# Two pairs of split-weight buffers and two more raw ones in a hybrid decoder step on eight cores

## The chip, the cores and the metric

The kernel runs on all eight cores of one Trainium2 chip, with the same program on each. The time is that of one execution in microseconds, taken from the slowest core. Each core has TensorE (PE, with its weight loads as PEld), VectorE (DVE), ScalarE (ACT), GpSimd (POOL) and SyncE (SP), which here issues the large transfers, and 16 DMA engines that carry them out.

## The reference

One layer of a hybrid decoder, for a prompt of 512 tokens and eight samples of one token, in fp32. What matters of it:

```
h = rms_norm(x)
z = h @ w_in                      # 2048 x 7168: q, k, v of the attention; q, f, i, g of the recurrence
o_att = differential attention (8 heads), then rms_norm
o_rnn = gated linear recurrence (8 heads, 128 x 128 state), rms_norm, * silu(g)
x = x + concat(o_att, o_rnn) @ w_out                             # 2048 x 2048
h = rms_norm(x)
g = h @ w_gate;  c = depthwise conv3(g) + conv_b                 # 2048 x 5632
x = x + (silu(c) * (h @ w_up)) @ w_down                          # 5632 x 2048
x = x + sigmoid(rms_norm(x) @ w_ple_gate) * (p @ w_ple_proj)     # 2048 x 2048, 256 x 2048
```

## The kernel before, in words

**Work of a core.** Each core owns 64 prompt tokens and two samples; with two tokens ahead of its own it carries M = 68 rows. Keys, values and the recurrence's state are made on every core from the whole prompt, so in the W_in part some weight groups meet 512 rows and others 68. From W_out on every product has 68 rows. Every core reads all weights.

**Chunks.** The weights come in 224 chunks of 512 rows by 512 columns (1 MB in fp32; the four of w_ple_proj are half as large). W_in is the first 56 (`C_OUT` = 56), W_out 16, gate and up 11 groups of 4 + 4, down 44, and the last part four times one half chunk (w_ple_proj) and four whole ones (w_ple_gate). The prediction numbers chunks from the first of W_out.

**One chunk's way.** SP loads it into a raw buffer. ScalarE copies it, rounded, into `w_hi` (`high`); VectorE subtracts that from the raw weights into `w_lo` (`low`); `w_hi` and `w_lo` together are a split pair. PE multiplies the hi and lo parts of the rows with `w_hi`, then the hi part with `w_lo` (`rows_chunk`), twelve matmuls of 512 columns for 68 rows. Each step tells the next by a count: `landed`, `hi_ready`, `lo_ready`, `w_used`.

**Rings.** `ring` gives each chunk, ahead of time, the raw buffer and the split pair that were used longest ago. `RAW_SLOTS` names the raw buffers and the chunk from which each may be used: three from the start, the others in the place of tiles of the attention and recurrence that are dead by then (`fb`, `fa`, six windows in the place of the split activations): 11 in all from chunk 6 of W_out. There are two split pairs, and a third from chunk 9 of W_out (`SPLIT_FROM`), in the place of the tiles `tok` (values, 2048 words per partition) and half of `kT` (attention weights).

**Order.** All orders are written out by hand, and every engine works its list in order. SP issues the chunks one by one (`weights`); before a chunk it waits until `w_lo` of the buffer's last chunk is made, or, at a buffer's first use, until what lay there is no longer needed. `AFTER` places the small tasks of PE, ScalarE and VectorE behind chunks: the task `av` of the second head group, which reads `tok` and `kT`, stands on PE behind chunk 3 of W_out. ScalarE makes `w_hi` of chunk x where PE has ended the chunk that last used its pair (`SPLIT_AT`). `x_mine` (the residual rows, 68 x 2048) and `p_mine` are loaded by SP between two chunks of W_out; VectorE adds W_out's product to `x_mine` after chunk 12 and the three behind it. At the start of the last part ScalarE takes a root for the norm, with table loads, and at the end of each of its groups VectorE makes two passes over the output tile `g_nat`.

Of the kernel before, what the change touches and what calls it, by code (L numbers as in the profile page):

```python
# [15 lines left out]
F32 = mybir.dt.float32  # L16
F32R = mybir.dt.float32r
# [6 lines left out]
P = 128  # L24
D = 2048
KT = D // P
# [32 lines left out]
COLS = 512  # L59
CK = 4  # L60
GH = COLS // P
NG = HEADS // GH
# [17 lines left out]
C_OUT = len(W_IN)  # L80
# [13 lines left out]
def end_of(name, g):  # L94

    return W_IN.index((name, g, IN_CHUNKS - 1))
# [27 lines left out]


RAW_SLOTS = [("kept", 0)] * 3 + [("fb", C_OUT - 5)] + [(f"window {i}", C_OUT - 3 + 3 * i) for i in (1, 2, 3) for _ in range(2)] + [("fa", C_OUT + 2)]
RAW_FROM = [c for _, c in RAW_SLOTS]
RAW_WHERE = [where for where, _ in RAW_SLOTS]
SPLIT_FROM = [0] * 2 + [C_OUT + 9]


def ring(first):

    out, last, uses = [], [None] * len(first), [0] * len(first)
    for c in range(C_END):
        s = min((s for s in range(len(first)) if first[s] <= c), key=lambda s: (-1 if last[s] is None else last[s], s))
        out.append((s, uses[s], last[s]))
        last[s], uses[s] = c, uses[s] + 1
    return out


RAW_RING, SPLIT_RING = ring(RAW_FROM), ring(SPLIT_FROM)

SPLIT_AT = {}
for _c in range(C_END):
    _slot, _, _last = SPLIT_RING[_c]
    _at = _last if _last is not None else max(SPLIT_FROM[_slot] - 3, -1)
    SPLIT_AT.setdefault(max(_at, *SPLIT_AT, -1) if SPLIT_AT else _at, []).append(_c)
# [143 lines left out]
def program(nc, a, o):  # L292
    ctx, mix_ctx, late_ctx, first_ctx = ExitStack(), ExitStack(), ExitStack(), ExitStack()
# [3 lines left out]
    def sb(name, shape, dt=F32, into=ctx):  # L297
        words[into] = words.get(into, 0) + int(np.prod(shape[1:]))
        return into.enter_context(nc.sbuf_tensor(name, shape, dt))
# [3 lines left out]
    def flag(name):  # L303
        if name not in S:
            S[name] = ctx.enter_context(nc.semaphore(name))
        return S[name]
# [11 lines left out]
    w_raw = [sb(f"w_raw{i}", [P, CK, COLS]) for i in range(RAW_WHERE.count("kept"))]  # L318
    w_hi = [sb(f"w_hi{i}", [P, CK, COLS], F32R) for i, c in enumerate(SPLIT_FROM) if c == 0]
    w_lo = [sb(f"w_lo{i}", [P, CK, COLS], F32R) for i, c in enumerate(SPLIT_FROM) if c == 0]  # L320

# [16 lines left out]
    fa = sb("fa", [P, GH, SEQ], F32, mix_ctx)  # L338
    fb = sb("fb", [P, GH, SEQ], F32, mix_ctx)
    at_tok = words[mix_ctx]  # L340
    tok = sb("tok", [P, TILES, COLS], F32, mix_ctx)
    kT = sb("kT", [P, HEADS, SEQ], F32, mix_ctx)
# [47 lines left out]
    def skip(to):  # L390

        sb(f"kept_to_{to}", [P, to - words[late_ctx]], F32, late_ctx)
# [9 lines left out]
    w_window = [sb(f"w_raw_window{i}", [P, CK, COLS], F32, late_ctx) for i in range(KT // CK - 1)]  # L402
# [10 lines left out]
    conv_smp = sb("conv_smp", [P, 2, FT, SLOTS], F32, late_ctx)  # L413

    skip(at_tok)
    more = [i for i, c in enumerate(SPLIT_FROM) if c]
    w_hi += [sb(f"w_hi{i}", [P, CK, COLS], F32R, late_ctx) for i in more]
    w_lo += [sb(f"w_lo{i}", [P, CK, COLS], F32R, late_ctx) for i in more]
    h2T_hi = sb("h2T_hi", [P, KT, M], F32R, late_ctx)
    h2T_lo = sb("h2T_lo", [P, KT, M], F32R, late_ctx)  # L420
    x_mine = sb("x_mine", [M, D], F32, late_ctx)
# [1 line left out]
    act_hi = sb("act_hi", [P, FT, M], F32R, late_ctx)  # L423
    act_lo = sb("act_lo", [P, FT, M], F32R, late_ctx)
    tap = sb("tap", [P, 2, CK, OWN], F32, late_ctx)
    w_raw += [fb[:, :, :]] + [w_window[x * (KT // CK - 1) + i] for i in range(KT // CK - 1) for x in range(2)] + [fa[:, :, :]]
    late_ctx.close()

    sb("before_xT", [P, at_tok], F32, first_ctx)
# [14 lines left out]

    landed = [flag(f"landed{i}") for i in range(len(RAW_FROM))]
    hi_ready, lo_ready, w_used = flag("hi_ready"), flag("lo_ready"), flag("w_used")
    bank_done = flag("bank_done")
    a_free = [flag(f"product{i}_free") for i in range(BANKS + 1)]
    b_full = flag("scratch_full")
    b_free = [flag(f"scratch{i}_free") for i in range(SCRATCH)]  # L450

    def raw(c):
        return w_raw[RAW_RING[c][0]]

    def parts(c):

        s = SPLIT_RING[c][0]
        return w_hi[s], w_lo[s]

    def flat(ap, c):  # L460
        return ap[:, 0:row_tiles(c), :].rearrange("p k n -> p (k n)")

    def task(*name):

        n = TASK_AT[name]
        return n % SCRATCH, n + 1
# [11 lines left out]
    def source(c):  # L478
        if c < C_OUT:
            return a["w_in"][c]  # L480
        if c < C_FFN:
            return a["w_out"][c - C_OUT]
        if c < C_DOWN:
            j, x = divmod(c - C_FFN, FFN_CHUNKS)
            return (a["w_gate"] if x < IN_CHUNKS else a["w_up"])[j * IN_CHUNKS + x % IN_CHUNKS]
        if c < C_PLE:
            return a["w_down"][c - C_DOWN]
        n, x = divmod(c - C_PLE, PLE_CHUNKS)
        return a["w_ple_proj"][n] if x == 0 else a["w_ple_gate"][n * IN_CHUNKS + x - 1]
# [5 lines left out]
    @block.sync  # L495
    def _(sync):
        def weights(c):

            s, use, last = RAW_RING[c]
            if last is not None:  # L500
                sync.wait_ge(lo_ready, last + 1)
            elif RAW_WHERE[s] == "fb":

                sync.wait_ge(b_full, task("or", NG - 1)[1])
                sync.wait_ge(flag("state_out"), 16 * STATE_DMAS * NG)
            elif RAW_WHERE[s] == "fa":

                sync.wait_ge(flag("rnn_mixed"), 1)
            elif RAW_WHERE[s] != "kept":

                sync.wait_ge(w_used, W_IN.index(("V", 1, int(RAW_WHERE[s][-1]) - 1)) + 1)
            if c == 0:
                h = CK * COLS // 2
                sync.dma_start(flat(raw(c), c)[:, 0:h], source(c)[:, 0:h]).then_inc(flag("first_half_in"), 16)
                columns_in(0, 1)
                sync.dma_start(flat(raw(c), c)[:, h:], source(c)[:, h:]).then_inc(landed[s], 16)
            else:
                sync.dma_start(flat(raw(c), c), source(c)).then_inc(landed[s], 16)

        def columns_in(kc, half=None):  # L520
            at, n, of = (kc * CK, CK, 0) if half is None else (kc * CK + half * CK // 2, CK // 2, half * CK // 2)
            name = f"xT_in{kc}" if half != 0 else "xT_half_in"
            sync.dma_start(xT[:, at:at + n, :].rearrange("p k t -> p (k t)"), a["xT"][kc][:, of * ROWS_T:(of + n) * ROWS_T]).then_inc(flag(name), 16)

        sync.dma_start(vecs[:, :], a["vecs"]).then_inc(flag("vecs_in"), 16)
        for c in range(C_END):
            if c == 0:
                columns_in(0, 0)
            elif c < IN_CHUNKS:
                columns_in(c)  # L530
            if c == end_of("K", 1):
                sync.dma_start(const[:, FEW:], a["consts"][:, FEW:]).then_inc(flag("more_const_in"), 16)
                sync.dma_start(conv_old[:, :, :, :].rearrange("p f s w -> p (f s w)"), a["conv_old"]).then_inc(flag("conv_old_in"), 16)
            if c == max(RAW_FROM) + 8:

                sync.wait_ge(w_used, C_OUT)
                sync.wait_ge(flag("rnn_mixed"), 1)
                sync.wait_ge(b_full, task("ap", NG - 1)[1])
                sync.dma_start(x_mine[:, :], a["x_mine"]).then_inc(flag("x_mine_in"), 16)
                sync.dma_start(p_mine[:, :], a["p_mine"]).then_inc(flag("p_in"), 16)  # L540
            weights(c)
        n = N_OUT - 1
        sync.wait_ge(flag("y_ready"), n + 1)
        sync.dma_start(o["y"][0:OWN, n * COLS:(n + 1) * COLS], g_nat[0:OWN, n % 2, :]).then_inc(flag("y_last_out"), 16)
        sync.dma_start(o["y"][OWN:M, n * COLS:(n + 1) * COLS], g_nat[OWN:M, n % 2, :]).then_inc(flag("y_last_out"), 16)
        sync.wait_ge(flag("y_last_out"), 32)
# [293 lines left out]
    def _(act):  # L840
# [11 lines left out]
        def func(out, in_, f, **kw):  # L852
            return nc.scalar.activation(out, in_, f, **kw)  # L853

        def high(c):

            s, use, _ = RAW_RING[c]
            act.wait_ge(landed[s], 16 * (use + 1))
            s, _, last = SPLIT_RING[c]
            if last is not None:  # L860
                act.wait_ge(w_used, last + 1)
            elif SPLIT_FROM[s]:

                act.wait_ge(b_full, task("av", 1)[1])
                act.wait_ge(flag("kv_out"), 16 * 4 * NG)
            func(flat(parts(c)[0], c), flat(raw(c), c), ACT.Copy).then_inc(hi_ready, 1)

        def inverse_root(at, n, width, n_rows, name):
# [32 lines left out]
        func(flat(parts(0)[0], 0)[:, h:], flat(raw(0), 0)[:, h:], ACT.Copy).then_inc(hi_ready, 1)  # L901
        columns_high(1)
        high(1)
        columns_high(2)

# [843 lines left out]
```

## Time and profile before

| what | value |
| --- | --- |
| runs | 1020.17, 1024.74 and 1115.37 us; median 1024.74 |
| profiled execution | 1018.87 us, span 1017.1 us on its slowest core |
| spans of the eight cores | 1013.3 to 1017.1 us |
| PE busy | 975.1 us (96%) |
| DVE, ACT, POOL busy | 673.9, 608.6, 173.5 us |
| data moved by DMA | 247.93 MB, mean 244 GB/s over the span |
| chain that ended last, by engine | PE 63%, DMA 24%, ACT 5%, DVE 4% |

Times in the profile are microseconds from the start of the span of one core, here the slowest, core 7. A busy PE is not PE at its peak, since the ends of matmuls are modelled and overlap; the distance between two matmuls' starts says more. The DMA share is the mean busy share of the core's 16 DMA engines.

### The profile page before, as it was taken

The page shows a single profiled execution, that of the slowest core. Times are in us where ns is not written, and L with a number is a line of the kernel's source. Part 1 is how long each engine was busy: PE and PEld are TensorE (multiplying, and loading weights), DVE is VectorE, ACT ScalarE, POOL GpSimd, SP SyncE. Part 2 cuts the span into 40 slices and gives each one's busy share as a digit, 9 for nine tenths or more (in the row PEclk, how much of TensorE's full clock was granted, in tenths as well). Part 3 has the DMA queues.
Part 4 walks back from the last instruction along what each step waited for, and adds up shares of the span by engine and source line. Part 5 has one row for each costly group of instructions (what it writes and reads, how often), then busy time and mean ns, then how long its engine had stood idle before and what let it go on. Part 6 is the DMA issues. An engine that isn't in the chain of part 4 may idle for free.

```text
span 1017.1 us, 11212 instructions; the slowest of 8 cores (1013.3 to 1017.1 us)
## 1 busy us (share of the span) xinstructions
PE 975.1 (96%) x4536; PEld 656.1 (65%) x4536; DVE 673.9 (66%) x603; ACT 608.6 (60%) x571; POOL 173.5 (17%) x141
## 2 busy tenths in 40 slices
PE   5999999999999999999999999999999998998897
PEld 4877767677776777778765566666555554555554
DVE  4847265577353673514279899988777777778777
ACT  4664473654423653233467887788777776666684
POOL 0100505100000000000200166654343320000000
PEclk9999999999999999999999999999999999999999
DMA  9636535544333344066999999999999999999992
GB/s 284 201 125 211 191 132 186 172 145 146 124 125 113 125 127 143 29 212 203 276 285 332 344 343 334 339 343 341 332 343 343 333 341 340 347 336 340 342 321 102
DMA packets 37403, 247.93 MB, mean 244 GB/s; under 512 B 5197, under 2 KB 5537, under 8 KB 8868
## 3 DMA queue, kind: packets, MB, share of 16 engines
q1 hardware_dynamic: 33784, 238.71, 69.7%
q0 software_dynamic: 3568, 8.51, 3.1%
q8 instruction: 36, 0.59, 0.2%
q14 instruction: 15, 0.12, 0.1%
HBM read 244.44 MB, written 2.81 MB: 243 GB/s over the span
## 4 chain that ended last, share of the span: by engine, by line
PE 63%; DMA 24%; ACT 5%; DVE 4%; issue 3%; SPq 0%; ACTq 0%; DVEq 0%
PE product L732 27%; PE product L733 9%; DMA w_raw_window<-in_w_down 9%; PE product L722 7%; PE product L718 7%; PE product L719 7%; DMA w_raw_window<-in_w_up 6%; ACT w_hi L853 3%; DVE w_lo L1161 3%; DMA w_raw<-in_w_down 3%; DMA w_raw_window<-in_w_gate 3%; DMA w_raw_window<-in_w_ple_gate 3%; PE scratch L551 1%; DMA w_raw<-in_w_in 1%; PE scratch L587 1%
## 5 line engine op out<-in xcount | busy, mean ns | idle before, releaser
L1161 DVE TENSOR_TENSOR w_lo<-w_raw,w_hi 128x2048 fp32r<-128x2048 f32 (+1 forms) x99 | 227.2, 2302 | 162.9 <-ACT w_hi L853 162.5
L853 ACT ACTIVATE w_hi<-w_raw 128x2048 fp32r<-128x2048 f32 (+1 forms) x100 | 187.5, 1879 | 158.8 <-PE product L732 76.8
L1161 DVE TENSOR_TENSOR w_lo<-w_raw_window,w_hi 128x2048 fp32r<-128x2048 f32 x92 | 213.2, 2325 | 58.5 <-ACT w_hi L853 58.4
L853 ACT ACTIVATE w_hi<-w_raw_window 128x2048 fp32r<-128x2048 f32 x92 | 174.7, 1905 | 61.8 <-DMA w_raw_window<-in_w_down 25.3
L732 PE MATMUL product<-w_hi,hT_hi 128*128 128x512 f32 x384 | 154.5, 402 | 12.2 <-ACT w_hi L853 12.2
L732 PE MATMUL product<-w_hi,hT_lo 128*128 128x512 f32 x384 | 152.1, 396 | 0.0
L718 PE MATMUL product<-w_hi,h2T_hi 128*68 128x512 f32 x352 | 139.6, 396 | 1.0 <-ACT w_hi L853 0.7
L719 PE MATMUL product<-w_hi,h2T_lo 128*68 128x512 f32 x352 | 138.6, 394 | 0.0
L722 PE MATMUL product<-w_lo,h2T_hi 128*68 128x512 f32 x352 | 96.5, 396 | 2.8 <-DVE w_lo L1161 2.6
L732 PEld LDWEIGHTS product<-w_hi,hT_hi 128*128 128x128 f32 x384 | 72.9, 190 | 34.8 <-ACT w_hi L853 12.6
L732 PE MATMUL product<-w_lo,hT_hi 128*128 128x512 f32 x384 | 93.2, 395 | 0.0
L732 PEld LDWEIGHTS product<-w_hi,hT_lo 128*128 128x128 f32 x384 | 72.9, 190 | 16.8 <-issue 0.5
L732 PEld LDWEIGHTS product<-w_lo,hT_hi 128*128 128x128 f32 x384 | 72.1, 188 | 17.1
L722 PEld LDWEIGHTS product<-w_lo,h2T_hi 128*68 128x68 f32 x352 | 47.2, 138 | 40.4 <-DVE w_lo L1161 11.5
L718 PEld LDWEIGHTS product<-w_hi,h2T_hi 128*68 128x68 f32 x352 | 48.7, 138 | 34.4 <-issue 3.1
L718 PE MATMUL product<-w_hi,act_hi 128*68 128x512 f32 x176 | 70.1, 398 | 0.4 <-ACT w_hi L853 0.3
L719 PE MATMUL product<-w_hi,act_lo 128*68 128x512 f32 x176 | 70.1, 398 | 0.0
L719 PEld LDWEIGHTS product<-w_hi,h2T_lo 128*68 128x68 f32 x352 | 48.7, 138 | 29.5
L1161 DVE TENSOR_TENSOR w_lo<-fb,w_hi 128x2048 fp32r<-128x2048 f32 (+1 forms) x17 | 38.7, 2278 | 28.8 <-ACT w_hi L853 28.7
L718 PE MATMUL product<-w_hi,mixT_hi 128*68 128x512 f32 x128 | 51.5, 402 | 2.6 <-ACT w_hi L853 2.6
L733 PE MATMUL product<-hT_hi,w_hi 128*128 128x512 f32 x128 | 52.4, 409 | 0.0
L733 PE MATMUL product<-hT_lo,w_hi 128*128 128x512 f32 x128 | 51.4, 402 | 0.0
(257 smaller groups left out, 1323.7 us busy)
## 6 DMA issues: line engine op xcount, KB each, us to landing
w_raw<-in_w_in SPq DMA_DIRECT2D x53, 1024.0 KB, 4.9
w_raw_window<-in_w_gate SPq DMA_DIRECT2D x24, 1024.0 KB, 23.8
w_raw_window<-in_w_up SPq DMA_DIRECT2D x24, 1024.0 KB, 25.0
w_raw_window<-in_w_down SPq DMA_DIRECT2D x24, 1024.0 KB, 29.7
w_raw<-in_w_gate SPq DMA_DIRECT2D x12, 1024.0 KB, 22.3
w_raw<-in_w_up SPq DMA_DIRECT2D x12, 1024.0 KB, 24.0
w_raw<-in_w_down SPq DMA_DIRECT2D x12, 1024.0 KB, 29.6
w_raw_window<-in_w_out SPq DMA_DIRECT2D x10, 1024.0 KB, 9.1
```

Of the source, the lines that this page charges most:

```text
L551: return pe.transpose(out, in_, ident[0:n, 0:n])
L587: mm = pe.matmul(bank[0:M, :], qT[half, n, :], kT[half, n, :], start=True, stop=True)
L718: pe.matmul(bank[0:M, :], hi[:, at + k, :], w_h[:, k, :], start=first and k == 0, stop=False)
L719: pe.matmul(bank[0:M, :], lo[:, at + k, :], w_h[:, k, :], start=False, stop=False)
L722: mm = pe.matmul(bank[0:M, :], hi[:, at + k, :], w_l[:, k, :], start=False, stop=last and k == n - 1)
L732: return pe.matmul(banks[b][:, :], x[:, part], ws[:, k, :], start=first, stop=stop)
L733: return pe.matmul(banks[b][:, :], ws[:, k, part], x, start=first, stop=stop)
L853: return nc.scalar.activation(out, in_, f, **kw)
L1161: dve.tensor_tensor(flat(lo, c), flat(raw(c), c), flat(hi, c).bitcast(F32), ALU.subtract).then_inc(lo_ready, 1)
```

## The change

The third split pair is given up. `SPLIT_FROM` has two entries, and the tiles `w_hi2` and `w_lo2` go; in their place stand two raw buffers, named `tok` and `kT`, for use from chunks 9 and 10 of W_out. Before its first load into either, SP waits until PE has ended `av` of the second head group and the keys and values have been written out. ScalarE waited for the same before its first use of the third pair, and no longer does. The loads of `x_mine` and `p_mine`, tied before to the last new buffer, now stand before chunk 15 of W_out (before: chunk 14).

```diff
 RAW_SLOTS = [("kept", 0)] * 3 + [("fb", C_OUT - 5)] + [(f"window {i}", C_OUT - 3 + 3 * i) for i in (1, 2, 3) for _ in range(2)] + [("fa", C_OUT + 2)]
+RAW_SLOTS += [(where, C_OUT + 9 + i) for i, where in enumerate(("tok", "kT"))]
-SPLIT_FROM = [0] * 2 + [C_OUT + 9]
+SPLIT_FROM = [0] * 2
...
-    more = [i for i, c in enumerate(SPLIT_FROM) if c]
-    w_hi += [sb(f"w_hi{i}", [P, CK, COLS], F32R, late_ctx) for i in more]
-    w_lo += [sb(f"w_lo{i}", [P, CK, COLS], F32R, late_ctx) for i in more]
+    w_tok = [sb(f"w_raw_{x}", [P, CK, COLS], F32, late_ctx) for x in ("tok", "kT")]
...
-    w_raw += [fb[:, :, :]] + [w_window[x * (KT // CK - 1) + i] for i in range(KT // CK - 1) for x in range(2)] + [fa[:, :, :]]
+    w_raw += [fb[:, :, :]] + [w_window[x * (KT // CK - 1) + i] for i in range(KT // CK - 1) for x in range(2)] + [fa[:, :, :]] + w_tok
...
+            elif RAW_WHERE[s] in ("tok", "kT"):
+
+                sync.wait_ge(b_full, task("av", NG - 1)[1])
+                sync.wait_ge(flag("kv_out"), 16 * 4 * NG)
...
-            if c == max(RAW_FROM) + 8:
+            if c == C_OUT + 15:
...
-            elif SPLIT_FROM[s]:
-
-                act.wait_ge(b_full, task("av", 1)[1])
-                act.wait_ge(flag("kv_out"), 16 * 4 * NG)
```

SP's list in the W_out part, from chunk 8 on. Before (each line a load into the buffer named first):

```order
L518 DMA w_raw1<-in_w_out 128x2048
L518 DMA w_raw2<-in_w_out 128x2048
L518 DMA fb<-in_w_out 128x2048
L518 DMA w_raw_window0<-in_w_out 128x2048
L518 DMA w_raw_window3<-in_w_out 128x2048
L518 DMA fa<-in_w_out 128x2048
L539 DMA x_mine<-in_x_mine 68x2048
L540 DMA p_mine<-in_p_mine 68x256
L518 DMA w_raw_window1<-in_w_out 128x2048
```

The second line is chunk 9, into a buffer that is free early; the line behind `p_mine` is chunk 14. The same place in the changed kernel:

```order
L521 DMA w_raw1<-in_w_out 128x2048
L521 DMA w_raw_tok<-in_w_out 128x2048
L521 DMA w_raw_kT<-in_w_out 128x2048
L521 DMA w_raw2<-in_w_out 128x2048
L521 DMA fb<-in_w_out 128x2048
L521 DMA w_raw_window0<-in_w_out 128x2048
L521 DMA w_raw_window3<-in_w_out 128x2048
L542 DMA x_mine<-in_x_mine 68x2048
L543 DMA p_mine<-in_p_mine 68x256
L521 DMA fa<-in_w_out 128x2048
```

Chunks 9 and 10 now go to `w_raw_tok` and `w_raw_kT`; the buffers that they had take chunks 11 and 12, and `x_mine` and `p_mine` follow chunk 14.

ScalarE's list in the same part, from `w_hi` of chunk 8 on, before (`mixT_hi` is a small task placed behind chunk 8, `square` the first one behind chunk 12):

```order
L853 ACTIVATE w_hi0<-w_raw1 128x2048
L853 ACTIVATE w_hi2<-w_raw2 128x2048
L853 ACTIVATE w_hi1<-fb 128x2048
L853 ACTIVATE w_hi0<-w_raw_window0 128x2048
L853 ACTIVATE mixT_hi<-scratch1 128x272
L853 ACTIVATE w_hi2<-w_raw_window3 128x2048
L853 ACTIVATE w_hi1<-fa 128x2048
L853 ACTIVATE w_hi0<-w_raw_window1 128x2048
L853 ACTIVATE w_hi2<-w_raw_window4 128x2048
```

And in the changed kernel:

```order
L856 ACTIVATE w_hi0<-w_raw1 128x2048
L856 ACTIVATE w_hi1<-w_raw_tok 128x2048
L856 ACTIVATE w_hi0<-w_raw_kT 128x2048
L856 ACTIVATE mixT_hi<-scratch1 128x272
L856 ACTIVATE w_hi1<-w_raw2 128x2048
L856 ACTIVATE w_hi0<-fb 128x2048
L856 ACTIVATE w_hi1<-w_raw_window0 128x2048
L856 ACTIVATE w_hi0<-w_raw_window3 128x2048
L856 ACTIVATE square,stat<-x_mine 68x512
```

Each small task stood behind `w_hi` of the third chunk after its own, and now stands behind that of the second.

## Rows read from the trace of the kernel before

**Rows 1.** Windows: length; busy PE, PEld, DVE, ACT, POOL; clock, DMA share, GB/s.

```profile
504.00:523.00 19.00, 18.68 (x138) 12.53 (x136) 11.88 (x6) 11.51 (x10) 4.11 (x5) 1.00 1.00 316
523.00:541.00 18.00, 17.30 (x78) 9.96 (x77) 12.89 (x9) 15.48 (x13) 0.00 (x0) 1.00 0.98 275
...
600.00:700.00 100.00, 100.00 (x459) 60.50 (x457) 89.90 (x45) 81.27 (x79) 58.90 (x31) 1.00 1.00 340
...
900.00:990.00 90.00, 82.19 (x351) 47.66 (x349) 70.03 (x42) 61.02 (x41) 0.58 (x1) 0.98 1.00 336
```

**Rows 2.** Waits of ScalarE: us in total, times, longest us.

```profile
ACT w_hi L853 <- DMA w_raw_window<-in_w_down: 25.3, 22, 1.6
```

**Rows 3.** Timeline of SP: start, us, line, what it issues.

```profile
439.77 0.33 SPq L518 DMA_DIRECT2D fb<-in_w_in  x1
...
489.85 1.35 SPq L518 DMA_DIRECT2D w_raw<-in_w_out  x2
...
502.43 8.28 SPq L518 DMA_DIRECT2D w_raw_window<-in_w_out  x2
512.76 0.33 SPq L518 DMA_DIRECT2D fa<-in_w_out  x1
513.20 0.62 SPq L539 DMA_DIRECT2D x_mine<-in_x_mine  x1
...
522.83 0.33 SPq L518 DMA_DIRECT2D w_raw<-in_w_gate  x1
```

**Rows 4.** Landing times, last: SP's issues at 439.77, 489.85, 512.76, 522.83.

```profile
fb<-in_w_in SPq DMA_DIRECT2D x1, 1024.0 KB, 5.2
...
w_raw<-in_w_out SPq DMA_DIRECT2D x1, 1024.0 KB, 14.6
...
fa<-in_w_out SPq DMA_DIRECT2D x1, 1024.0 KB, 10.2
...
w_raw<-in_w_gate SPq DMA_DIRECT2D x1, 1024.0 KB, 18.7
```

**Rows 5.** Timeline of PE: start, us, the two parts of av.

```profile
518.55 3.66 PE L676 MATMUL scratch<-tok,kT 128*68 128x128 f32 x32
522.14 1.03 PE L679 MATMUL scratch<-past,const 128*2 128x128 f32 x8
```

**Rows 6.** Timeline of ScalarE: w_hi of chunks 104 and 167.

```profile
816.34 1.92 ACT L853 ACTIVATE w_hi<-w_raw 128x2048 fp32r<-128x2048 f32 x1 [1.74 <-DMA w_raw<-in_w_down]
...
1005.12 1.92 ACT L853 ACTIVATE w_hi<-fa 128x2048 fp32r<-128x2048 f32 x1 [0.57 <-DMA fa<-in_w_ple_gate]
```

**Rows 7.** Timelines of ScalarE and VectorE: chunk 3, with two pairs.

```profile
511.64 1.92 ACT L853 ACTIVATE w_hi<-w_raw_window 128x2048 fp32r<-128x2048 f32 x1 [1.49 <-PE product L722]
...
513.59 2.29 DVE L1161 TENSOR_TENSOR w_lo<-w_raw_window,w_hi 128x2048 fp32r<-128x2048 f32 x1 [0.86 <-ACT w_hi L853]
```

**Rows 8.** Timeline of PE: the w_lo passes of chunks 4 and 5.

```profile
525.00 1.08 PE L722 MATMUL product<-w_lo,mixT_hi 128*68 128x512 f32 x4
...
527.77 1.08 PE L722 MATMUL product<-w_lo,mixT_hi 128*68 128x512 f32 x4
```

**Rows 9.** Timeline of ScalarE: a silu; w_hi of chunks 33 and 41.

```profile
593.88 0.43 ACT L853 ACTIVATE silu<-conv 128x272 f32<-128x272 f32 x1 [2.22 <-POOL conv L1627]
...
603.93 1.92 ACT L853 ACTIVATE w_hi<-w_raw_window 128x2048 fp32r<-128x2048 f32 x1
...
626.43 1.92 ACT L853 ACTIVATE w_hi<-w_raw 128x2048 fp32r<-128x2048 f32 x1
```

**Rows 10.** Timelines of ScalarE and VectorE in the last part.

```profile
973.56 1.28 ACT L853 ACT_TABLE_LOAD   x1
...
977.98 0.69 ACT L853 ACTIVATE g_nat<-product,stat 68x512 f32<-68x512 f32 x1
978.56 1.90 ACT L853 ACTIVATE w_hi<-fa 128x2048 fp32r<-128x2048 f32 x1
...
991.00 0.68 DVE L1408 TENSOR_TENSOR g_nat<-g_nat,product 68x512 f32<-68x512 f32 x1
```

## The prediction

> **What bounds the kernel now.** I number the weight chunks from the first of W_out: W_out is chunks 0 to 15, the gate and up projections 16 to 103 (11 groups of 8), the down projection 104 to 147, the last part (4 groups of a half chunk and 4 whole ones) 148 to 167. Read the windows first [rows 1]. From 504 us on the DMA share is 0.98 to 1.00 and stays there to 990, at 336 to 340 GB/s from 600; PE has idle time only late (82 of 90 us busy at the end). The clock is at 0.98 to 1.00 and plays no part. The waits say the same from the consumer's side: ScalarE, which makes w_hi of every chunk, waits 22 times for weights of the down projection [rows 2]. So the second half is one stream of weights, and the time is where that stream starts, what it carries and how late its last chunk is used.
>
> Its rate: chunk 16 is issued at 522.83 [rows 3] and lands 18.7 us later [rows 4], at 541.5. Chunk 104 lands at 816.3 and chunk 167 at 1005.1, since ScalarE had waited for each and starts then [rows 6]. That is (816.3 - 541.5) / 88 = 3.12 us a chunk. PE needs less: 2.77 us between the last passes of two chunks in a row [rows 8]. A DMA that lands 18.7 us after its issue has some five chunks ahead of it, so the queue is never short of work. The end is 1017.1 - 1005.1 = 12.0 us after the last landing.
>
> **The new wait on SP.** SP issues all weights in order. Chunks 8 and 9 are issued at 489.85 and just after [rows 3]; chunk 8 lands 14.6 us later [rows 4], at 504.5. In the change chunk 9 goes to the new buffer in tok's place, and SP stands before it until PE has ended the task av of the second head group (and until K and V are written out, which I take to be over by then: POOL starts that as soon as V is there). av's last group runs from 522.14 for 1.03 us [rows 5]: 523.2. What is queued behind the waiting instruction is every later weight and x_mine. PE does not need chunk 9 yet: the last passes of chunks 4 and 5 start at 525.00 and 527.77 [rows 8], so three more at 2.77 and a pass of 1.08 bring it there near 537. Up to av nothing else moves: ScalarE and VectorE already work there with two pairs.
>
> So the stream stands from 504.5 to 523.2, where before it was full (316 GB/s from 504 to 523 [rows 1]). Step by step: the first chunk after an empty queue lands after 5.2 us, as the one issued at 439.77 did [rows 3, 4], so chunk 9 lands at 528.4. Chunk 16 is 7 chunks later, 7 x 3.12 = 21.8 us, and x_mine with p_mine also comes before it, as now. These two are dear: chunk 13 is issued at 512.76 and lands 10.2 us later, at 523.0 [rows 3, 4]; chunk 16 lands at 541.5, so 18.5 us for three chunks and x_mine, of which 3 x 3.12 = 9.4 are the chunks: 9.1 us for x_mine and p_mine. Chunk 16 then lands at 528.4 + 21.8 + 9.1 = 559.3 instead of 541.5: **17.8 us later**. From there the stream is full in both kernels, and nothing gives this back: the buffered lead that hides it near 560 is used up before the end, as the waits for the down projection show [rows 2].
>
> Bounds. If x_mine cost its bytes alone (0.61 MB at 340 GB/s, 1.8 us), the shift is 10.5. If the seven chunks go as slowly as 8 to 13 did, (523.0 - 504.5) / 5 = 3.7 us each, it is 21.9. I take 3.12, since what slowed that stretch (page gathers and V going out) is done by 523, and 9.1 for x_mine, since its transfer is the same one.
>
> The Trainium skill, "DMA: Bandwidth & Descriptors", section "Why a DMA increments its semaphore by 16 and not by 1", says that a transfer is cut over the largest number of engines, up to 16, that divides its rows: 68 rows go over 4 engines, 17 rows each, where a chunk gives each engine 8. By that x_mine holds back those four by an estimated 17/8 x 3.12 = 6.6 us, the shift would be 15.3, and the forecast 2.5 lower. The window from 523 to 541 (share 0.98, only 275 GB/s [rows 1]) agrees in kind: engines busy, bytes missing.
>
> **Two more raw buffers** put up to two more chunks into a queue that is never empty. Worth nothing; the cover is that stream itself.
>
> **The third split pair goes.** w_hi of chunk c can start when PE has ended chunk c-2, not c-3. The loop of two pairs stands in the trace before chunk 9: w_hi starts 0.1 us after PE's pass, 1.92 us; w_lo right behind, 2.29 us, to 515.88 [rows 7]; then PE's w_lo pass, 1.08 [rows 8]: 511.5 to 517.0, 5.45 us for two chunks, 2.73 each. PE's own 2.77 hides that, and the stream's 3.12 still more.
> - Gate and up: a group takes 22.5 us when PE sets the pace (626.43 - 603.93 [rows 9]); the stream needs 8 x 3.12 = 25.0. ScalarE stands 2.22 us before a silu, for POOL [rows 9]; with two pairs such a stop reaches PE. Up to 2.5 us a group is hidden, and the down projection gives back 44 x (3.12 - 2.77) = 15 us more. Zero; without that cover, the second rival.
> - Last part: here it costs. In the group's first steps ScalarE is held from 973.56 to 978.56 by the root and its tables [rows 10], so chunk 156 is about 5 us late. Three pairs let PE run at 4 x 2.77 + 1.39 = 12.5 us a group against the stream's 4.5 x 3.12 = 14.0, and the lateness is gone before chunk 167, which ScalarE awaits again [rows 6]. With two pairs the half chunk buys no time (the whole chunk behind it must still keep 5.45 us from the one before it), and the sigmoid (0.69) and two VectorE passes (0.68 and like it) [rows 10] stand in the loop: with t the end of the last group, w_lo of the first two whole chunks ends at t + 4.35 and, behind the two passes, t + 8.05, PE ends them at t + 5.45 and t + 9.15, and two more at 2.77 give t + 14.7. That is over 14.0, so nothing is caught up: 5 us of lateness and some 0.7 in the one full group left, **5.5 us** more at the end. Bounds: 0, if the loop recovers as before; 9, if each start of a group costs another 1.5.
>
> The tile list, the moved test for x_mine (chunk 15, right after chunk 14, instead of before chunk 14) and the two waits that ScalarE loses cost nothing: they issue no more instructions. x_mine lands near 553 (chunk 14 at 528.4 + 5 x 3.12 = 544.0, and 9.1); VectorE wants it after chunk 12, near 548, a wait of some 5 us that the landing of chunk 15 (556) covers.
>
> **Sum.** 17.8 + 5.5 = 23.3 us on the profiled execution: span 1040.4, time 1018.87 + 23.3 = 1042.2. The runs shown beside it are 1020.17 and a median of 1024.74, 1.3 and 5.9 above; I put the forecast 3 above: **1045**.
>
> **Rivals.**
> - *The gap costs less* (x_mine by its bytes, or lateness recovered): 10.5 to 17.8 with 0 to 2 at the end, 1030 to 1041. For it: x_mine's price is one reading. Against: 316 GB/s were moving in the gap.
> - *Two pairs become the bound.* If a group of gate and up took 28 us, 11 x 3 = 33, less 15 given back, 18 more: about 1060. For it: the stops before a silu [rows 9], and VectorE busy for 90 of 100 us there [rows 1]. Against: the loop's 5.45.
> - *Not slower: depth is worth rate.* If the queue, not the engines, held the stream at 340 GB/s, two more buffers could lift it. From chunk 16 to 167 takes 463.6 us; to win back 23.3 it must run at 340 x 463.6 / 440.3 = 358 GB/s; at 365, 463.6 x (1 - 340/365) = 32 off, 1012 on the profiled execution, near 1015. The Trainium skill, "Perfetto Trace Analysis", section "Optimization Strategy", reads a gap that repeats on the engine that should be full as a sign of too few buffers, and ScalarE's 22 waits look like one. Against, from the rows: the DMA share is already 0.98 to 1.00.
> - That the change does not do what it says is out: SP's rows show both new buffers in use.
>
> **Numbers.** Forecast 0.62 (1036 to 1053), smaller gap 0.23, two pairs 0.09, depth 0.06. The range 1031 to 1060 leaves out the depth case and the edges of the others. Two per cent, about what a measurement of this kernel tells from no change, is 20.4 us. The forecast lies just above it: 0.53 of its 0.62 beyond, the rest within; with the second rival, slower 0.62. Within 2%: 0.09 + 0.23 + 0.04 of the depth case, 0.36. Faster 0.02, the rest of that case.
>
> **What would show it.** SP's issues should have a gap from about 491 to 523.2, the DMA share near 0 from 505 to 524, chunk 16 landing near 559 and chunk 104 near 834; the spacing of w_hi in the down projection should stay 3.1 us. ScalarE's wait for DMA should begin before 600, not near 700. At the end, w_hi of chunk 167 should start some 5 us after its landing, behind PE. Wrong, if PE's waits for w_hi or w_lo fill the gate and up part while landings run ahead, or if the share in the gap stays high.

## The result and the profile after

The changed kernel takes 1058.38 us in the median of five runs (1045.28 to 1092.23), against 1024.74 before; the ratio is 1.0278, 95% interval 1.0226 to 1.0330. In three of the five runs one die had a lower granted clock, which lifts the median above 1045.28 and 1048.43, the other two; the profiled execution is one of the three (cores 6 and 7 at 0.94), so the rows below are those of its core 0 (clock 0.991, span 1043.8), and the comparisons further down leave disturbed executions out.

SP's timeline in the W_out part (start, us, line, what it issues), to be read against [rows 3]:

```profile
488.08 0.33 SPq L521 DMA_DIRECT2D w_raw<-in_w_out  x1
522.38 0.33 SPq L521 DMA_DIRECT2D w_raw_tok<-in_w_out  x1
522.81 0.37 SPq L521 DMA_DIRECT2D w_raw_kT<-in_w_out  x1
...
526.64 0.35 SPq L542 DMA_DIRECT2D x_mine<-in_x_mine  x1
527.04 0.34 SPq L543 DMA_DIRECT2D p_mine<-in_p_mine  x1
527.43 1.92 SPq L521 DMA_DIRECT2D fa<-in_w_out  x1
529.39 5.75 SPq L521 DMA_DIRECT2D w_raw_window<-in_w_gate  x2
```

The first line is chunk 8, the second chunk 9: between them SP issues nothing for 34 us, and the wait ends with `av`, whose last group runs on PE from 521.31 for 1.04 us. Of chunks 9, 15 (`fa`) and the first of gate, 16, the view of DMA issues gives the time to landing (last column):

```profile
w_raw_tok<-in_w_out SPq DMA_DIRECT2D x1, 1024.0 KB, 6.8
...
fa<-in_w_out SPq DMA_DIRECT2D x1, 1024.0 KB, 33.9
w_raw_window<-in_w_gate SPq DMA_DIRECT2D x1, 1024.0 KB, 34.4
```

Chunk 9 lands at 529.2, chunk 16 at 529.39 + 34.4 = 563.8. The windows (length; busy PE, PEld, DVE, ACT, POOL; clock, DMA share, GB/s) answer to [rows 1]:

```profile
504.00:523.00 19.00, 18.68 (x138) 12.36 (x137) 12.03 (x6) 11.53 (x11) 4.11 (x5) 1.00 0.03 9
523.00:541.00 18.00, 17.29 (x77) 9.97 (x76) 12.62 (x8) 13.58 (x12) 0.00 (x0) 1.00 0.95 291
541.00:562.00 21.00, 14.41 (x58) 8.29 (x57) 12.57 (x11) 8.68 (x7) 0.00 (x0) 0.80 1.02 288
600.00:700.00 100.00, 96.23 (x432) 55.34 (x433) 80.70 (x43) 76.68 (x72) 34.75 (x29) 1.00 1.00 339
900.00:990.00 90.00, 86.07 (x360) 46.54 (x359) 71.23 (x43) 56.83 (x37) 0.00 (x0) 1.00 0.99 339
```

In the first, 316 GB/s have become 9, and PE loses nothing by it: 18.68 us busy in both kernels. PE pays from 541 to 562, where it is idle for 6.6 of 21 us:

```profile
558.23 0.69 PE L554 MATMUL scratch<-const,x_mine 68*128 68x68 f32 x4 [6.59 <-DVE x_mine L1321]
```

It stands from 552 to 558 for VectorE, which waits for `x_mine`. The granted clock then is 0.50, the lower of its two levels, from 554 to 562 (0.80 in the mean of the window). From 600 on share and rate are those of before, so the second half is the same stream, started later. At the end ScalarE's timeline shows the last part:

```profile
1006.85 1.06 ACT L856 ACTIVATE w_hi<-fa 128x1024 fp32r<-128x1024 f32 x1 [1.19 <-PE product L725]
...
1021.44 1.06 ACT L856 ACTIVATE w_hi<-w_raw_window 128x1024 fp32r<-128x1024 f32 x1 [0.85 <-PE product L725]
...
1033.26 1.92 ACT L856 ACTIVATE w_hi<-w_raw 128x2048 fp32r<-128x2048 f32 x1 [1.60 <-PE product L725]
```

The first two are the half chunks 158 and 163, one group of 14.6 us; the third is chunk 167, which SP had issued at 994.82 and which landed 29.9 us later, at 1024.7. It starts 8.5 us after that, behind PE (6.8 to 7.8 us on cores 1 to 3), where in [rows 6] it started on its landing.

| | before | changed |
| --- | --- | --- |
| chunk 16 lands (median of cores 4 to 7 before, 0 to 5 after) | 541.8 | 561.7 |
| chunk 104 lands (likewise) | 815.3 | 835.3 |
| chunk 167 lands (median of all cores before, 0 to 3 after) | 1003.7 | 1023.4 |
| span less last landing (median of all cores before, 0 to 3 after) | 12.1 | 18.1 |

The stream is 20.0 us late at chunk 16, 20.0 at chunk 104, 19.7 at the last: nothing between gave any of it back. The rest, some 6 us, arose behind the landings of the last part.

### The profile page after: what moved, and what is told of

It is laid out like the page before. It is cut to its first block, busy times and chain, and to the rows that moved or that the text cites. A ratio compares the mean times of both kernels' runs of the same rounds, so it can differ in the third digit from the quotient of the medians.

```text
span 1062.8 us, 11214 instructions; the slowest of 8 cores (1034.7 to 1062.8 us)
## 1 busy us (share of the span) xinstructions
PE 1016.2 (96%) x4536; PEld 682.2 (64%) x4536; DVE 671.5 (63%) x603; ACT 611.4 (58%) x571; POOL 135.4 (13%) x141
## 4 chain that ended last, share of the span: by engine, by line
PE 73%; DMA 10%; DVE 7%; ACT 6%; issue 3%; SPq 1%; ACTq 0%; DVEq 0%
PE product L735 26%; PE product L725 12%; PE product L721 10%; PE product L722 10%; PE product L736 9%; DMA w_raw_window<-in_w_down 6%; DVE w_lo L1160 5%; ACT w_hi L856 5%; DMA fa<-in_w_out 3%; PE scratch L554 2%; PE scratch L590 1%; DMA w_raw<-in_w_in 1%; PE scratch L650 1%; PE scratch L679 1%; ACT tok L856 1%
## 5 line engine op out<-in xcount | busy, mean ns | idle before, releaser
L1160 DVE TENSOR_TENSOR w_lo<-w_raw,w_hi 128x2048 fp32r<-128x2048 f32 x93 | 214.4, 2308 | 178.8 <-ACT w_hi L856 178.7
L856 ACT ACTIVATE w_hi<-w_raw 128x2048 fp32r<-128x2048 f32 (+1 forms) x94 | 177.3, 1886 | 170.8 <-PE product L735 82.2
L1160 DVE TENSOR_TENSOR w_lo<-w_raw_window,w_hi 128x2048 fp32r<-128x2048 f32 x78 | 179.2, 2301 | 56.3 <-ACT w_hi L856 56.1
L856 ACT ACTIVATE w_hi<-w_raw_window 128x2048 fp32r<-128x2048 f32 x78 | 148.4, 1903 | 61.3 <-PE product L725 50.3
L735 PE MATMUL product<-w_hi,hT_lo 128*128 128x512 f32 x384 | 155.9, 406 | 0.0
L721 PE MATMUL product<-w_hi,h2T_hi 128*68 128x512 f32 x352 | 147.2, 418 | 1.4 <-ACT w_hi L856 1.4
L722 PE MATMUL product<-w_hi,h2T_lo 128*68 128x512 f32 x352 | 146.2, 415 | 0.0
L725 PE MATMUL product<-w_lo,h2T_hi 128*68 128x512 f32 x352 | 103.1, 418 | 4.4 <-DVE w_lo L1160 4.3
L721 PEld LDWEIGHTS product<-w_hi,h2T_hi 128*68 128x68 f32 x352 | 52.4, 149 | 35.5 <-ACT w_hi L856 3.3
L1160 DVE TENSOR_TENSOR w_lo<-fb,w_hi 128x2048 fp32r<-128x2048 f32 x14 | 32.1, 2292 | 32.4 <-ACT w_hi L856 32.4
```

What stands on the lines that cost most here:

```text
L721: pe.matmul(bank[0:M, :], hi[:, at + k, :], w_h[:, k, :], start=first and k == 0, stop=False)
L722: pe.matmul(bank[0:M, :], lo[:, at + k, :], w_h[:, k, :], start=False, stop=False)
L725: mm = pe.matmul(bank[0:M, :], hi[:, at + k, :], w_l[:, k, :], start=False, stop=last and k == n - 1)
L735: return pe.matmul(banks[b][:, :], x[:, part], ws[:, k, :], start=first, stop=stop)
L1160: dve.tensor_tensor(flat(lo, c), flat(raw(c), c), flat(hi, c).bitcast(F32), ALU.subtract).then_inc(lo_ready, 1)
```

## Experiments

The theory is the prediction's: the wait costs an idle stream, the third pair is worth something in the last part only, two more raw buffers are worth nothing. The first four kernels were timed on a chip that granted a lower clock on all dies (means of 0.91 to 0.97, and 1042.69 us for the kernel before); all four were timed again on chips at 0.99. Both belong to the answer.

**The wait alone.** The kernel before, with

```diff
+            if c == C_OUT + 9:
+                sync.wait_ge(b_full, task("av", NG - 1)[1])
+                sync.wait_ge(flag("kv_out"), 16 * 4 * NG)
```

> The kernel before with one thing more: SP waits ahead of chunk 9 for av of the second head group and for K and V to be written out. Three split pairs and eleven raw buffers stay. Theory 1 (the wait costs, by an idle stream): SP stands from about 491 to 523, chunk 16 lands near 560 instead of 541.5, the end comes 17 to 20 us later, and the last part is as before (w_hi of chunk 167 starts as it lands). Rival (the cost of the change lies in the missing third pair, which can no longer make up for late chunks): with three pairs the lateness is made good before the end, and the kernel is at most 5 us slower.

At the lower clock the ratio is 1.0120 (1.0083 to 1.0158), 12.5 us: neither of the two expected numbers. The windows of core 0, one of the four that end last, say why:

```profile
541.00:562.00 21.00, 12.70 (x51) 7.35 (x49) 7.88 (x6) 5.80 (x4) 0.00 (x0) 0.83 1.02 285
600.00:700.00 100.00, 100.00 (x407) 60.86 (x406) 76.09 (x40) 73.77 (x69) 25.22 (x28) 0.81 1.00 340
700.00:800.00 100.00, 100.00 (x408) 60.77 (x407) 76.19 (x40) 71.84 (x66) 26.48 (x27) 0.82 1.00 340
```

At a clock of 0.81 PE has no idle time at all. The stream runs at its 340 GB/s but ahead of PE, and w_hi of the last chunk starts only 16 us after the landing, behind PE. On cores 4 to 7 (clock 0.93 to 0.94) it starts at most 2.4 us after it. Where PE sets the pace, a late stream costs only what PE had to stand for. So the same kernel once more:

> The wait alone once more, since the first time all dies had a mean granted clock of 0.91 to 0.94 and PE, not the stream, set the pace. Theory 1, now with its condition: where the clock is at 0.99, as in the two profiled executions that the prediction rests on, the end comes 17 to 20 us later than before and the last part is as before; where it is near 0.93, 10 to 14 us later, since PE then needs over 3.12 us a chunk and takes back part of the late start. Rival (third pair makes up for late chunks): at a clock of 0.99 at most 5 us.

On a chip at 0.99: ratio 1.0222 (1.0195 to 1.0249), 22.7 us, the direction of the first theory and somewhat more than its 17 to 20. SP stands and catches up as in the changed kernel (core 0; two chunks in the first line, the second of which waits):

```profile
489.47 34.61 SPq L518 DMA_DIRECT2D w_raw<-in_w_out  x2
524.13 0.42 SPq L518 DMA_DIRECT2D fb<-in_w_out  x1
...
527.67 0.33 SPq L542 DMA_DIRECT2D x_mine<-in_x_mine  x1
```

And with three pairs ScalarE still waits for the last weights, not for PE:

```profile
1027.95 1.92 ACT L856 ACTIVATE w_hi<-fa 128x2048 fp32r<-128x2048 f32 x1 [0.57 <-DMA fa<-in_w_ple_gate]
```

The end comes 11.8 to 13.5 us after the last landing on the eight cores, against 11.8 to 14.1 in the kernel before. The rival, that three pairs make the lateness good, falls. The wait is the larger part of the change, by far.

**Two pairs alone, and the third pair in the last part only.** The kernel before with, in the first case (the two tiles' place stays empty),

```diff
-SPLIT_FROM = [0] * 2 + [C_OUT + 9]
+SPLIT_FROM = [0] * 2
```

and in the second

```diff
+SPLIT_FROM = [0] * 2 + [C_PLE]
```

> The kernel before with two split pairs, and nothing in the place of the third: eleven raw buffers, no new wait. Theory 1: the stream up to chunk 147 is as before (chunk 16 at 541, chunk 104 at 816, both within 2 us); only the last part is longer, by 5 to 7 us, with w_hi of chunk 167 that much after its landing. Rival (two pairs bind in gate and up): ScalarE waits for PE before w_hi through gate and up, raw buffers come free later, chunk 104 lands 5 us or more later than 816, and the end is 15 us or more later.

> The kernel before with the third split pair in use only from the first chunk of the last part (chunk 148) on; up to there two pairs. Theory 1 (the third pair is worth something in the last part alone): as fast as before, within 2 us, and w_hi of chunk 167 starts as it lands. Rival (its worth lies in gate, up and down): as slow as two pairs alone, 5 us or more.

At the lower clock: 1.0091 (1.0046 to 1.0136) and 1.0033 (1.0005 to 1.0060). Two pairs cost 9.5 us, the last part accounts for some two thirds of it, and about 3 us remain elsewhere. The bound of the first theory, 2 us, was missed there. Again at 0.99:

> Two pairs alone once more, on whatever clock the chip grants. At 0.99, Theory 1: no gap, chunk 104 lands within 2 us of before, each full group of the last part takes 14.6 us as in the changed kernel, w_hi of chunk 167 starts 5 to 8 us after its landing, and the end comes 5 to 6 us later (the changed kernel less the wait alone, measured on one chip: 5 to 6). Rival (the two costs don't add: without the gap the lead of 12 us at chunk 16 pays for two pairs): no change beyond 2 us. Near 0.93 again 9 us, most of it in gate and up.

> The third pair in use from the last part on, once more. At a clock of 0.99, Theory 1: as before within 2 us, since gate, up and down lose nothing with two pairs. Rival (the down projection needs it too): 3 us or more slower than before.

1.0049 (1.0033 to 1.0065), 5.0 us, and 1.0001 (0.9991 to 1.0011). That is the sharpest pair of the study: the third pair's whole worth at this clock is in the last 20 chunks. ScalarE's timeline with two pairs (core 0; chunks 158, 163, 167) shows the same loop as in the changed kernel, without any gap in the stream ahead of it:

```profile
986.33 1.06 ACT L854 ACTIVATE w_hi<-w_raw_window 128x1024 fp32r<-128x1024 f32 x1 [0.84 <-PE product L723]
...
1000.92 1.06 ACT L854 ACTIVATE w_hi<-w_raw 128x1024 fp32r<-128x1024 f32 x1 [0.85 <-PE product L723]
...
1012.74 1.92 ACT L854 ACTIVATE w_hi<-fa 128x2048 fp32r<-128x2048 f32 x1 [1.60 <-PE product L723]
```

14.6 us a group again, and chunk 167, landed at 982.65 + 21.3 = 1003.9, starts 8.8 us late (5.8 to 8.8 on the eight cores). With the third pair back for these chunks it starts as it lands (core 0):

```profile
1012.48 1.92 ACT L853 ACTIVATE w_hi<-fa 128x2048 fp32r<-128x2048 f32 x1 [0.57 <-DMA fa<-in_w_ple_gate]
```

In gate and up the same kernel runs on two pairs, and with weights lying ready there PE and the loop set the pace. Chunks 24 and 104 on ScalarE:

```profile
585.57 1.94 ACT L853 ACTIVATE w_hi<-fa 128x2048 fp32r<-128x2048 f32 x1
...
827.82 1.93 ACT L853 ACTIVATE w_hi<-w_raw 128x2048 fp32r<-128x2048 f32 x1
```

That is 24.2 us a group of 8, against 22.5 with three pairs ([rows 9]) and 25.0 for the stream. So two pairs do cost 1.7 us a group here, and 0.8 us of cover is what keeps it off the end. In the first timing of this kernel, at the lower clock, a group took 25.3 us on core 0: the cover was gone.

**The raw buffers alone.** The changed kernel with the wait moved to where av has about ended:

```diff
-RAW_SLOTS += [(where, C_OUT + 9 + i) for i, where in enumerate(("tok", "kT"))]
+RAW_SLOTS += [(where, C_OUT + 16 + i) for i, where in enumerate(("tok", "kT"))]
```

> The changed kernel with one number changed: the two new raw buffers may be used from chunks 16 and 17 on, not from 9 and 10, so that SP comes to their wait when av has about ended. Theory 1: no gap, chunk 16 lands near 543 instead of 561; what is left is the last part, 5 to 7 us slower than before, the same as two pairs alone. Rival (depth is worth something to the stream): faster than two pairs alone by 3 us or more, with landings closer than 3.12 us in gate and up.

> The two new raw buffers from chunks 16 and 17 on, with two pairs, once more. At a clock of 0.99, Theory 1 (depth is worth nothing): the same as two pairs alone within 2 us, chunk 104 landing at 816 within 3. Rival (depth is worth something): 3 us or more faster than two pairs alone.

1.0110 (1.0061 to 1.0160) at the lower clock, 1.0041 (1.0026 to 1.0056) at 0.99: both times the same as two pairs alone. The windows from 504 to 523 and 600 to 700 (core 0, at 0.99) show a full stream at the usual rate:

```profile
504.00:523.00 19.00, 18.68 (x139) 12.30 (x137) 12.71 (x7) 11.77 (x10) 4.11 (x5) 1.00 1.00 324
...
600.00:700.00 100.00, 96.76 (x431) 55.20 (x429) 80.98 (x44) 76.74 (x70) 35.09 (x30) 1.00 1.00 337
```

Thirteen raw buffers are worth no more than eleven. The Trainium skill, "Perfetto Trace Analysis", section "Optimization Strategy", reads a gap that repeats on the engine that should be full as a possible sign of too few buffers; the trace does not agree here, since the gaps were ScalarE's, and the engines that should be full, the DMA's, had none (share 1.00). And the one number, 9 or 16, is worth most of the change: 1.0257 to 1.0278 against 1.0041.

**The price of x_mine.** First the changed kernel again beside the others, and the changed kernel with x_mine and p_mine ahead of SP's wait:

```diff
-            if c == C_OUT + 15:
+            if c == C_OUT + 9:
```

> The changed kernel once more, beside the others on one chip. At a clock of 0.99: 25 us over before (19 from the stream, 6 in the last part). Near 0.93: the sum of the wait alone (12.5) and two pairs alone (9.5), 22 us, if the two costs add.

> The changed kernel with x_mine and p_mine loaded ahead of chunk 9's wait, so that they move while SP stands and the stream is idle. Theory 1 (x_mine holds the stream for 9 to 11 us, read as a landing distance of 14.0 us between chunks 14 and 15 of the changed kernel): chunk 16 lands 9 to 11 us earlier than in the changed kernel, near 551, and at a clock of 0.99 the end comes 9 to 11 us earlier. Rival (x_mine costs its bytes, and something else slows the stream there): 1.8 us earlier.

The changed kernel: 1.0257 (1.0235 to 1.0280), 26 us; wait alone and two pairs alone make 22.7 + 5.0 = 27.7, so within the intervals they add. With x_mine first it takes 1035.12 and 1037.65 us, against 1046.47, 1047.96 and 1048.68: 11 us less. SP's timeline (core 1):

```profile
512.94 0.33 SPq L542 DMA_DIRECT2D x_mine<-in_x_mine  x1
513.32 0.30 SPq L543 DMA_DIRECT2D p_mine<-in_p_mine  x1
523.25 0.36 SPq L521 DMA_DIRECT2D w_raw_tok<-in_w_out  x1
```

Chunk 16 lands at 553.1, on the same core of the changed kernel at 564.0. Counted from the issue of chunk 9, the median over the cores at 0.99 falls from 40.1 to 28.6 us. So x_mine and p_mine, 0.6 MB, hold a full stream for 11.5 us, six times what their bytes are worth.

How x_mine moves shows in this kernel, where nothing else is in the queue (windows of core 1):

```profile
514.30:520.80 6.50, 6.50 (x44) 4.82 (x43) 4.17 (x3) 4.11 (x3) 0.00 (x0) 1.00 0.25 85
```

A mean share of 0.25 for 6.5 us is four of the sixteen engines, and 85 GB/s for that long is x_mine's 544 KB. In the full stream of the changed kernel it goes more slowly. There chunk 14 lands at 545.7 and VectorE gets x_mine at 557.4 (core 0), and in between all engines are counted busy while they move 216 GB/s instead of 339:

```profile
550.00:556.00 6.00, 1.64 (x8) 0.64 (x5) 0.40 (x1) 0.86 (x1) 0.00 (x0) 0.81 1.02 216
```

At that rate the 6.5 us become an estimated 6.5 x 339 / 216 = 10.2, near the 11.5. Why transfers take longer there is not shown.

Then the kernel before, with the two loads cut (what waits for them then counts 32 instead of 16):

```diff
-                sync.dma_start(x_mine[:, :], a["x_mine"]).then_inc(flag("x_mine_in"), 16)
-                sync.dma_start(p_mine[:, :], a["p_mine"]).then_inc(flag("p_in"), 16)
+                for r in (slice(0, OWN), slice(OWN, M)):
+                    sync.dma_start(x_mine[r, :], a["x_mine"][r, :]).then_inc(flag("x_mine_in"), 16)
+                    sync.dma_start(p_mine[r, :], a["p_mine"][r, :]).then_inc(flag("p_in"), 16)
```

> The kernel before with the loads of x_mine and p_mine cut in two, 64 rows and 4 rows. Theory 1 (68 rows go over four of the sixteen engines): the 64 rows spread over all, the distance from chunk 13 to 14 falls from 12.7 us to about 5 (3.12 and 1.8 for the bytes), chunk 16 lands near 534, and at a clock of 0.99 the end comes 6 to 8 us earlier than before. Rival (the price is not a matter of engines): no change beyond 1 us.

0.9963 (0.9939 to 0.9987), 3.8 us faster than before: the one version that beats both kernels, and at the end about half of what the first theory expected. Chunks 13, 14 and 16 on core 0 (issued at 512.74, 515.89, 522.81):

```profile
fa<-in_w_out SPq DMA_DIRECT2D x1, 1024.0 KB, 13.8
w_raw_window<-in_w_out SPq DMA_DIRECT2D x1, 1024.0 KB, 15.8
w_raw<-in_w_gate SPq DMA_DIRECT2D x1, 1024.0 KB, 13.8
```

From 13 to 14 are 5.1 us, as expected, but on this core chunk 13 itself comes at 526.5, against 522.7 in the kernel before, and chunk 16 lands at 536.6. Over all eight cores (medians) chunk 13 comes where it did, the distance from 13 to 14 falls from 13.3 to 5.5 us, and chunk 15 lands 8.1 us earlier, chunk 24 5.9, chunk 104 4.7 and chunk 167 2.1. Part of the decline may lie with the kernel before, whose traced execution took 2.2 us less than its median beside this run; the rest is open.

By the Trainium skill, "DMA: Bandwidth & Descriptors", section "Why a DMA increments its semaphore by 16 and not by 1", 68 rows occupy four engines with 17 rows each, and the cut leaves at most 5, where a chunk puts 8 in 3.12 us: an estimated 12/8 x 3.12 = 4.7 us less. The trace agrees with the four engines (share 0.25 above), and the gain lies on both sides of the estimate, 8.1 us at chunk 15 and 3.8 in the time.

How a few engines can hold everything shows at the other end. The windows of core 0 before the last landing, 1003.0 in both kernels, first of the kernel before, then with the cut:

```profile
988.00:993.00 5.00, 5.00 (x23) 3.00 (x22) 4.76 (x4) 4.35 (x4) 0.53 (x1) 1.00 1.01 338
993.00:998.00 5.00, 5.00 (x24) 2.96 (x23) 4.48 (x4) 2.98 (x2) 0.00 (x0) 1.00 0.63 231
998.00:1003.00 5.00, 5.00 (x23) 3.01 (x22) 4.51 (x3) 4.30 (x3) 0.00 (x0) 1.00 0.15 64
```

```profile
988.00:993.00 5.00, 5.00 (x23) 3.03 (x22) 4.81 (x4) 4.30 (x4) 0.53 (x1) 1.00 1.01 332
993.00:998.00 5.00, 5.00 (x24) 2.98 (x22) 4.47 (x4) 2.98 (x2) 0.00 (x0) 1.00 0.90 308
998.00:1003.00 5.00, 5.00 (x23) 2.96 (x22) 4.53 (x3) 4.29 (x3) 0.00 (x0) 1.00 0.24 97
```

And the last 10 us before it, at 1012.0, in the changed kernel with x_mine first:

```profile
1001.99:1006.99 5.00, 4.47 (x20) 2.68 (x20) 3.96 (x3) 2.56 (x3) 0.00 (x0) 1.00 0.96 359
1006.99:1011.99 5.00, 4.21 (x19) 2.24 (x18) 2.89 (x3) 3.28 (x4) 0.00 (x0) 1.00 0.65 247
```

A mean share of 0.15 over the last 5 us means that in the mean two or three of sixteen engines still work while the others have run dry. Some engines stay behind from somewhere earlier, and the last chunk waits for them. That x_mine is one reason is supported by what happens without it in the stream. In the last two stretches of 5 us the median share over the cores is 0.55 and 0.16 in the changed kernel, and 0.99 and 0.58 with x_mine first; it is 0.57 and 0.14 in the kernel before, and 0.90 and 0.26 with the cut. It is not the only reason: two pairs alone, with the whole load in the stream, end at 0.97 and 0.34. Which engines they are the trace does not name.

## Why the prediction came out as it did

**The bound** was read rightly: one weight stream, late by a constant 20 us from chunk 16 to chunk 167. But it holds at the clock of [rows 1] only. "The clock plays no part" was a statement about one execution; on the chip of the first timings PE was the bound for most of the second half, on the cores that ended last (0.91 to 0.92), and the same wait cost 12.5 us instead of 22.7. The prediction had no rival for that.

**The new wait** went as described: SP standing from 488.4 to 522.4 (forecast 491 to 523.2), share 0.03 in the gap, chunk 9 at 529.2 (528.4), chunk 104 at 835 (834), ScalarE's first wait for weights at chunk 15, at 561. **The step that failed is the size of this term**, 17.8 us: it was 20.0 in the landings and 22.7 (19.9 to 25.4) in the time of the wait alone. Two parts of it were too small. From chunk 9 to 14 pass 16.5 us (median of cores 0 to 5) instead of 5 x 3.12 = 15.6. From chunk 14 to 16, with x_mine between, pass 16.4 instead of 6.2 + 9.1 = 15.3. So the price of x_mine, taken over as 9.1 because "its transfer is the same one", was 10.2 here by the same reckoning (9.8 to 12.1 on these cores), and 11.5 by taking it out. Why it cost more here than in [rows 3, 4] stays open. The estimate of 6.6, by which the shift would have been 15.3, is what x_mine takes in an empty queue (6.5), and too low in a full one. The rival "the gap costs less" erred twice over: x_mine does not cost its bytes, and the lateness is not recovered.

**x_mine's arrival**, "a wait of some 5 us that the landing of chunk 15 covers": VectorE waited 7.0 us and PE behind it 6.6, which put w_lo of chunk 14 at 558.0 instead of 551, and chunk 15 landed at 561.3. Since w_lo of chunk 14 ended at 560.3, the wait was covered, by 1.0 us.

**Two more raw buffers** worth nothing: shown, by two kernels that differ in them and in x_mine's place by one chunk, 1.0041 and 1.0049, with overlapping intervals.

**The third pair** was put at 0 up to chunk 147 and 5.5 in the last part; measured 0.1 (-0.9 to 1.1) and 5.0 (3.4 to 6.7). The loop's 14.7 us a group is 14.6 in the traces. The lateness of chunk 167 was larger than the 5 us of the text, 6.8 to 8.5 on cores 0 to 3 of the changed kernel and 5.8 to 8.8 with two pairs alone. The margin in gate and up was thinner than the text suggests (24.2 of 25.0, and 25.3 at the lower clock), which fits the 3 us that the second rival, two pairs as the bound, gains at that clock.

**The sum**, 23.3 over the profiled execution, came out 26 to 28. The 3 us that the forecast was put above its own sum were meant for the scatter of the runs; that they also covered most of the miss was luck.

## What to carry to other kernels

A wait on a queue that issues in order costs what the stream behind it loses, not what the waiting consumer loses: when a buffer is taken over from a live tile, name the first load that uses it by when the tile dies, not by when the ring could first take it (here chunk 16 instead of 9 saved 22 of 26 us). In a full stream the price of a small odd transfer is read by taking it out; here it was six times what the bytes are worth, and cutting 68 rows into 64 and 4 gave part of it back. Before trading a compute buffer for a transfer buffer, ask of each stage which of the two waits ends last there, at every clock that the chips grant.

## What was not expected of the hardware

The granted clock of the kernel before differs from chip to chip: means of 0.91 to 0.95 on all dies and 1042.69 us on one, 0.99 and 1021.12 or 1025.16 us on two others. It changes which resource binds, and with that the price of each part of a change: 12.5 against 22.7 us for the wait, 9.5 against 5.0 for the pair.

A mean DMA share of 1.00 for 480 us does not mean that the engines end together: in the kernel before, the last 5 us up to the last landing ran at 0.15 (core 0). Cutting the two 68-row loads gave 3.8 us, and a share of 0.24 in the same 5 us leaves room for more.
